# Key/value order, a fourth pair of store buffers, single second-norm scalings and zeros by GpSimd in a hybrid diffusion layer on 8 cores

**Profile.** The page is one execution under the profiler, slowest core; times in us unless marked ns, Lnnn a source line. Parts: engine busy times, 40 slices in busy tenths (PEclk is TensorE's granted clock), DMA queues, the critical chain, the costliest instruction groups (busy, mean ns, idle before and its releaser), DMA issues.

```text
span 827.0 us, 14235 instructions; the slowest of 8 cores (820.5 to 827.0 us)
## 1 busy us (share of the span) xinstructions
PE 736.0 (89%) x4670; PEld 422.2 (51%) x4740; DVE 474.4 (57%) x714; ACT 360.4 (44%) x614; POOL 221.4 (27%) x246
## 2 busy tenths in 40 slices
PE   0288799797879999999898989999999999999997
PEld 0244355354545555565666455556655556544443
DVE  2145564458746755653435598888888888311112
ACT  1155455585374454422424474555556655200000
POOL 4144200230100000015141723433333333223330
PEclk9999799998799999999899999999999999999999
DMA  8999822196496876229537652932222222213111
GB/s 158 196 265 244 197 53 52 18 138 105 78 158 119 142 132 111 52 46 213 144 59 191 117 102 47 153 58 52 52 52 52 52 40 52 51 52 90 71 70 64
DMA packets 31146, 84.65 MB, mean 102 GB/s; under 512 B 7010, under 2 KB 16610, under 8 KB 25444
## 3 DMA queue, kind: packets, MB, share of 16 engines
q0 software_dynamic: 18432, 70.85, 46.1%
q1 hardware_dynamic: 12644, 12.89, 5.1%
HBM read 128.89 MB, written 10.49 MB: 169 GB/s over the span
## 4 chain that ended last, share of the span: by engine, by line
PE 76%; DMA 6%; DVE 6%; issue 5%; ACT 4%; POOL 1%; DVEq 0%; ACTq 0%; POOLq 0%; SPq 0%
PE ps L826 17%; PE ps L845 14%; PE ps L830 9%; PE ps L737 6%; PE ps L763 4%; PE ps L789 3%; DMA sb_xin<-xp 3%; DMA nv<-sb_vf 3%; PE ps L750 3%; PE ps L626 2%; PE ps L701 2%; PE ps L604 2%; PE ps L615 2%; PE ps L716 2%; PE ps L680 2%
## 5 line engine op out<-in xcount | busy, mean ns | idle before, releaser
L1039 DVE SCALAR_TENSOR_TENSOR sb_tab<-ps,sb_cvec,sb_tab 128x510 f32<-128x510 f32 (+1 forms) x264 | 196.1, 748 | 31.0 <-ACT sb_tab L1023 13.0
L826 PE MATMUL ps<-sb_hT_p,sb_ring 128*128 128x512 bf16 x682 | 151.3, 379 | 1.8 <-DVE sb_tab L1039 0.5
L1023 ACT ACTIVATE sb_tab<-ps,sb_cvec 128x512 f32<-128x512 f32 x132 | 102.4, 777 | 94.6 <-PE ps L826 61.5
L491 POOL TENSOR_TENSOR sb_actT<-sb_tab 128x512 bf16<-128x512 f32 x66 | 83.8, 1270 | 147.8 <-ACT sb_tab L1004 147.8
L845 PE MATMUL ps<-sb_ring,sb_actT 128*128 128x512 bf16 x517 | 113.4, 379 | 0.6
L826 PEld LDWEIGHTS ps<-sb_hT_p,sb_ring 128*128 128x128 bf16 x704 | 68.6, 98 | 78.9 <-issue 0.8
L845 PEld LDWEIGHTS ps<-sb_ring,sb_actT 128*128 128x128 bf16 x528 | 51.7, 98 | 62.1
L830 PE MATMUL ps<-sb_hT_s,sb_ring 128*128 128x258 bf16 x704 | 81.0, 273 | 1.0 <-DVE sb_tab L1039 1.0
L830 PEld LDWEIGHTS ps<-sb_hT_s,sb_ring 128*128 128x128 bf16 x704 | 68.3, 97 | 14.7 <-issue 1.3
L1031 DVE TENSOR_TENSOR sb_ybuf<-ps,sb_GF 128x512 f32<-128x512 f32 x24 | 16.6, 692 | 93.3 <-PE ps L845 93.3
L947 ACT ACTIVATE sb_PT<-ps 128x514 bf16<-128x514 f32 (+1 forms) x72 | 44.3, 615 | 54.8 <-PE ps L701 54.2
(11 more groups left out here) (190 smaller groups left out, 1048.6 us busy)
## 6 DMA issues: line engine op xcount, KB each, us to landing
sb_ring<-w_mod POOLq DMA_DIRECT2D x12, 1024.0 KB, 11.9
sb_ring<-w_in POOLq DMA_DIRECT2D x11, 1024.0 KB, 18.8
sb_ring<-w_up POOLq DMA_DIRECT2D x11, 1024.0 KB, 10.2
sb_ring<-w_pn POOLq DMA_DIRECT2D x4, 1024.0 KB, 12.3
sb_xres_p<-xp POOLq DMA_DIRECT2D x8, 512.0 KB, 11.9
sb_ring<-w_down POOLq DMA_DIRECT2D x4, 1024.0 KB, 8.5
yp<-sb_ybuf SPq DMA_DIRECT2D x16, 256.0 KB, 2.0
sb_EB<-eb POOLq DMA_DIRECT2D x4, 708.0 KB, 12.1
```

The source lines that it names most:

```text
L491: e.tensor_tensor(out=dst, in0=tab[:, s, 0, :], in1=tab[:, s, 1, :], op=ALU.mult).then_inc(*inc("act.T", k))
L826: i = e.matmul(ps[:, b, :], lhsT=r[:, kc, o0:o0 + 128], rhs=hT_p[:, kc, t * 512:(t + 1) * 512], start=kc == 0, stop=kc == 7)
L1023: e.activation(out=dst, in_=src, func=AF.Identity, scale=cvc[:, ch, 1:2], bias=cvc[:, ch, 3:4]).then_inc(*inc("cv.%s0" % nm, k))
L1039: return e.scalar_tensor_tensor(out=out, in0=a, scalar=s, in1=b, op0=op0, op1=op1)
```

**Starting point.**

| what | value |
|---|---|
| time, median of 3 runs (range) | 828.49 us (827.83 to 829.34) |
| the profiled execution's own time | 828.6 us |
| its span, slowest core | 827.0 us |
| spans of the eight cores | 820.5 to 827.0 us |
| TensorE matmul busy | 736.0 us, 89% of the span |
| VectorE, ScalarE, GpSimd busy | 474.4, 360.4, 221.4 us |
| the chain that ended last, by engine | TensorE 76%, DMA 6%, VectorE 6%, issue 5%, ScalarE 4%, GpSimd 1% |

**Task.**

```python
def _layer(x, cond, attend, ...):
    sa, ca, ga, sf, cf, gf = _modulation(cond, w_mod, b_mod)
    h = _modulated_norm(x, norm_mix_g, sa, ca)
    p, q, k, v, gp, gn = _mixer_inputs(h, w_in, q_norm_g, k_norm_g)   # q and k RMS-normalised per head
    na = attend(q, k, v)                     # dense (context) or 2-D neighbourhood + cached keys (latent)
    pool = _pool_mixer(p, pool_w, pool_scale)
    x = x + ga * _merge(pool, na, gp, gn, w_pool_proj, w_na_proj, w_o)
    h = _modulated_norm(x, norm_ffn_g, sf, cf)
    x = x + gf * _conv_ffn(h, w_up, ffn_conv_w, ffn_conv_b, w_down)
    return x, k, v                           # k and v of the context tokens are outputs too
```

**Patch.** Loads are reordered: the first four token chunks now stand ahead of the second, third and fourth modulation unit, and chunks 4 to 7 ahead of the value weights. The plan of the key/value stage is reordered: the first norm is done two chunks at a time, and the prompt's value products come after the products of both groups of keys. A fourth pair of buffers for keys and for values (`kf3`, `vf3`) lies in ring slot 2, whose next weights (the pooling unit) are asked for after the stores. The zeros around the latent queries are written by GpSimd after the latent keys, no longer by VectorE in the query stage. In the late stage the four scalings of a group (NX) are spread between the evictions of the merge.

```diff
@@ -71,15 +71,14 @@
-    out = N(0, 1, 2, 3) + R(0, 3) + X(0, 1, 2, 3) + T(0, 0, 1, 2, 3) + [("MOD", 3)]
-    out += K(0) + K(1) + KR(0) + K(2) + KR(1) + N(4) + K(3) + KR(2) + N(5) + V(0) + KR(3) + R(4, 5) + N(6) + X(4, 5) + V(1) + N(7) + V(2) + K3(0) + R(6, 7)
-    out += X(6, 7) + V(3) + K3(1) + T(1, 0, 1) + K3(2) + T(1, 2, 3)
-    out += K(4) + K(5) + K3(3) + KR(4) + K(6) + KR(5) + N(8) + K(7) + KR(6) + N(9) + V(4) + KR(7) + N(10) + R(8, 10) + X(8, 9, 10) + V(5) + K3(4) + N(11) + V(6) + K3(5)
-    out += T(2, 0, 1) + N(12) + V(7) + K3(6) + T(2, 2) + N(13) + K3(7) + T(2, 3) + R(11, 13) + X(11, 12, 13)
+    out = N(0, 1) + R(0, 1) + X(0, 1) + N(2, 3) + R(2, 3) + X(2, 3) + T(0, 0, 1, 2, 3) + [("MOD", 3)]
+    out += N(4, 5) + R(4, 5) + X(4, 5) + N(6, 7) + R(6, 7) + X(6, 7) + K(0) + K(1) + KR(0) + K(2) + KR(1) + T(1, 0) + K(3) + KR(2) + T(1, 1) + KR(3) + T(1, 2, 3) + K3(0)
+    out += K(4) + K3(1) + K(5) + KR(4) + K(6) + KR(5) + N(8) + K(7) + KR(6) + V(0) + KR(7) + N(9) + R(8, 9) + K3(2) + V(1) + X(8) + K3(3) + X(9) + V(2) + N(10) + K3(4) + V(3) + N(11)
+    out += R(10, 11) + K3(5) + X(10) + T(2, 0) + V(4) + X(11) + T(2, 1) + N(12) + K3(6) + V(5) + T(2, 2) + N(13) + R(12, 13) + K3(7) + X(12) + V(6) + T(2, 3) + V(7) + X(13)
...
-        more = [N(14), N(15), N(16), R(14, 16) + X(14, 15, 16)] if g == 2 else [[]] * 4
+        more = [N(14), N(15) + R(14, 15) + X(14), X(15) + N(16), R(16, 16) + X(16)] if g == 2 else [[]] * 4
@@ -188,13 +187,14 @@
-    R = lambda a, b: [("NR", (a, b))] + [("NX", k) for k in range(a, b + 1)]
+    NX = lambda *ks: [("NX", k) for k in ks]
+    R = lambda a, b: [("NR", (a, b))]
     out = S(0, "BDAC") + S(1, "BD") + [("U", "g10")] + S(1, "AC") + [("WO", 0), ("WO", 1)] + [("U", "res%d" % t) for t in range(4, 8)] + [("NQ", 0), ("WO", 2), ("NQ", 1), ("WO", 3), ("NQ", 2)]
-    out += S(2, "BD") + [("NQ", 3)] + R(0, 3) + S(2, "AC") + S(3, "BD") + [("U", "g11"), ("T2", (0, 0)), ("T2", (0, 1))] + S(3, "AC") + [("U", "pn1"), ("T2", (0, 2)), ("WO", 4), ("T2", (0, 3)), ("WO", 5)]
-    out += S(4, "BD") + [("NQ", 4), ("WO", 6), ("NQ", 5)] + S(4, "AC") + [("WO", 7), ("NQ", 6)] + S(5, "BD") + [("U", "up0"), ("NQ", 7)] + [("U", "res%d" % t) for t in range(8, 12)] + S(5, "AC")
-    out += S(6, "BD") + R(4, 7) + S(6, "AC") + S(7, "BDAC") + [("T2", (1, i)) for i in range(4)] + [("U", "up1"), ("WO", 12), ("U", "up2"), ("WO", 8), ("NQ", 12)] + R(12, 12)
+    out += S(2, "BD") + [("NQ", 3)] + R(0, 3) + NX(0) + S(2, "A") + NX(1) + S(2, "C") + NX(2) + S(3, "BD") + NX(3) + [("U", "g11"), ("T2", (0, 0)), ("T2", (0, 1))] + S(3, "AC") + [("U", "pn1"), ("T2", (0, 2)), ("WO", 4), ("T2", (0, 3)), ("WO", 5)]
+    out += S(4, "BD") + [("NQ", 4), ("WO", 6), ("NQ", 5)] + S(4, "AC") + [("WO", 7), ("NQ", 6)] + S(5, "BD") + [("U", "up0"), ("NQ", 7)] + R(4, 7) + [("U", "res%d" % t) for t in range(8, 12)] + S(5, "A") + NX(4) + S(5, "C") + NX(5)
+    out += S(6, "BD") + NX(6) + S(6, "A") + NX(7) + S(6, "C") + [("T2", (1, 0))] + S(7, "BD") + [("T2", (1, 1))] + S(7, "AC") + [("T2", (1, i)) for i in (2, 3)] + [("U", "up1"), ("WO", 12), ("U", "up2"), ("WO", 8), ("NQ", 12)] + R(12, 12) + NX(12)
     for k in range(8, 12):
-        out += ([("WO", k + 1)] if k < 11 else []) + [("NQ", k)] + R(k, k)
+        out += ([("WO", k + 1)] if k < 11 else []) + [("NQ", k)] + R(k, k) + NX(k)
@@ -267,6 +267,7 @@
+    kf3, vf3 = sb("kf3", [128, 8, 2, 64], F32, R0_ + 16384), sb("vf3", [128, 8, 2, 64], F32, R0_ + 20480)
@@ -328,8 +330,9 @@
-    kfc = lambda c: kf[:, (c // 2) % 3, :, c % 2, :]
-    vfq = lambda q: vf2[:, :, :, :] if q % 3 == 2 else vf01[:, q % 3, :, :, :]
+    kfq = lambda q: kf3[:, :, :, :] if q == 3 else kf[:, q, :, :, :]
+    kfc = lambda c: kfq(c // 2)[:, :, c % 2, :]
+    vfq = lambda q: (vf2, vf3)[q - 2][:, :, :, :] if q > 1 else vf01[:, q, :, :, :]
@@ -365,27 +368,31 @@
-        for u in (0, 1, 2, 3):
-            x_load(u)
-            mod_unit(u, u)
+        for c, u in ((0, None), (1, 0), (2, None), (3, 1), (None, 2), (None, 3)):
+            if c is not None:
+                x_load(c)
+            if u is not None:
+                mod_unit(u, u)
...
             e.dma_start(out=flat(R[4][:, 4 * half:4 * half + 4, :]), in_=w_in[2, :, 2048 * half:2048 * half + 2048]).then_inc(*dma("k%d" % half))
+        for c in range(4, 8):
+            x_load(c)
         in_unit("v", 0, 3, ("V.mm", 16))
-        for c in range(4, 15):
+        for c in range(8, 15):
             x_load(c)
...
         x_load(16)
         in_unit("q", 1, 1, ("Q.mm", (3, 3)))
-        in_unit("p", 2, 0, ("PS.mm", 3))
         for step, c in kv_plan:
             if step == "K":
                 e.wait_ge(*at("K.n", c))
-                if c >= 6:
-                    e.wait_ge(*at("nk%d" % (c // 2 % 3), c // 2 - 3))
+                if c == 6:
+                    for f in ring.take("ring2", ("kv3",), (("nk3", 3), ("nv3", 3), ("K.kb", 7), ("V.cp", 7)))[1]:
+                        e.wait_ge(*at(*f))
@@ -395,15 +402,23 @@
+        in_unit("p", 2, 0, ("PS.mm", 3))
         mod_unit(6, 3)
+
         e.wait_ge(*at("n.tr", (4, 3)))
         e.wait_ge(*at("K.tr", 7))
-        for q in range(1, 4):
-            e.wait_ge(*at("nv%d" % (q % 3), q))
+        for q in range(4):
+            e.wait_ge(*at("nv%d" % q, q))
         p16 = pT_p[:, :, :, :].rearrange("p g s c -> p (g s) c")
         e.memset(p16[:, :, 0:8], 0.0).then_inc(*inc("P.pad0"))
         e.memset(p16[:, :, 264:272], 0.0).then_inc(*inc("P.pad"))
         mod_unit(7, 0)
+        e.wait_ge(*at("P.pad"))
+        e.wait_ge(*at("KS.mm", (4, 3)))
+        for q in range(4):
+            e.wait_ge(*at("nk%d" % q, q))
+        for o in range(2):
+            e.memset((Q_s, Q1_s)[o][64 - 64 * o:128 - 64 * o, :, 0:514], 0.0).then_inc(*inc("Q.zero", o))
         mod_unit(8, 3)
@@ -1142,9 +1157,8 @@
                 e.wait_ge(*at("V.mm", c))
-                if c >= 6:
-                    e.wait_ge(*at("nv%d" % (c // 2 % 3), c // 2 - 3))
-                    e.wait_ge(*at("V.cp", c - 6))
+                if c == 6:
+                    e.wait_ge(*at("mod.mm", 2))
@@ -1163,13 +1177,9 @@
                 if k == (0, 2):
-                    for q in (1, 2, 3):
-                        e.wait_ge(*at("nk%d" % (q % 3), q))
+                    e.wait_ge(*at("Q.zero", 1))
                 if j >= 2 and t < 2:
                     e.wait_ge(*at("S.mm", (j - 2, 3)))
-                if k == (0, 2):
-                    for o in range(2):
-                        e.memset((Q_s, Q1_s)[o][64 - 64 * o:128 - 64 * o, :, 0:514], 0.0)
```

More of the change, by code:

```diff
@@ L310, in _write_program @@
     tiles = [k for step, k in ffn_plan if step == "F"]
+    norm_ends = [k[1] for step, k in kv_plan if step == "NR"]
     gn = lambda g: 4 if g < 2 else 3
@@ L1106, in norm_x @@
         def norm_x(c):
-            e.wait_ge(*at("rs", ("n", next(b for b in (3, 5, 7, 10, 13, 16) if c <= b))))
+            e.wait_ge(*at("rs", ("n", next(b for b in norm_ends if c <= b))))
             ts(xh[:, c % 8, :], xat(c), st_x[:, c:c + 1], ALU.mult).then_inc(*inc("n.xh", c))
@@ L1346, in store_k @@
             e.wait_ge(*at("K.g", 2 * q + 1))
-            e.dma_start(out=nk[q].rearrange("h (p t) d -> p h (t d)", t=2), in_=kf[:, q % 3, :, :, :].rearrange("p h t d -> p h (t d)")).then_inc(*dma("nk%d" % (q % 3), q))
+            e.dma_start(out=nk[q].rearrange("h (p t) d -> p h (t d)", t=2), in_=kfq(q).rearrange("p h t d -> p h (t d)")).then_inc(*dma("nk%d" % q, q))
         def store_v(q):
             e.wait_ge(*at("V.vf", 2 * q + 1))
-            e.dma_start(out=nv[q].rearrange("h (p t) d -> p h (t d)", t=2), in_=vfq(q).rearrange("p h t d -> p h (t d)")).then_inc(*dma("nv%d" % (q % 3), q))
+            e.dma_start(out=nv[q].rearrange("h (p t) d -> p h (t d)", t=2), in_=vfq(q).rearrange("p h t d -> p h (t d)")).then_inc(*dma("nv%d" % q, q))
         for q in range(4):
```

**Forecast.** The prediction took TensorE's path as the bound, before and after. Its terms, 2 + 4 + 2 + 4 + 3 = 15 us, taken from 828.5 us gave 813.5 us, range 805 to 822.

**After the run.** Run time went down by 1.5%.

The changed kernel takes 816.6 us, 11.7 us less than the 828.2 us of before on the same chip; the ratio is 0.9854 with a 95% interval of 0.9838 to 0.9869.

The account below looks back on a forecast made before the run.

Parts of the forecast that it names:

- one term of 8 us: Key/value stage: 2 us from an earlier start, 4 us of idle time and 2 us of clock.
- First keys 2 us earlier by loading chunk 3 sooner: Start of the kernel: chunk 3 lands near 40 us against 42, its transposes done before the last modulation unit; about 2 us.
- 4 us of idle time and 2 us of clock won in the key/value stage by the fourth pair: Between 80 and 100 us: a fourth buffer pair ends the seventh value chunk's 26 us store wait; 4 us idle, 2 clock.
- The values taken out of the gap cost some of that: Key/value stage: keys first moves about 7 us of value products from a gap, so prompt transposes wait for normalisation there.
- The clock term of 2 us there: Key/value stage, clock 0.75 between 80 and 100 us: sixteen products take 5.28 us, later 2.62; 2 us won.
- The zeros, 4 us: Query buffers: GpSimd zeroes them in the preceding key/value phase, ending TensorE's 4.3 us wait for VectorE; 4 us off.
- The single scalings, 3 us: Late stage: 6.5 us of waits are two runs of four scalings ahead of an eviction; taken singly, about 3 us won.
- The rival: TensorE runs dry after the first block of keys, and the pooling weights come too late, about 831 us: Key/value stage: values behind all keys, stores later, pooling weights arriving after the queries; about 831 us; chance of slower 0.05.

**Why the prediction was right in its total and wrong in one of its parts.**

The main cause of the measured 11.7 us is two groups of waits taken from TensorE behind the key/value stage, together with the lower clock that followed them: the zeros of the query buffers, worth 7.1 us (with VectorE writing them again the kernel took 823.6 us instead of 816.6), and the runs of four scalings in the late stage, worth 4.6 us (with the old late plan 821.2 us). The two add up to 11.7 us, all of it. Each was undone alone; both together were not. Reordering the key/value stage and its fourth pair of buffers are worth nothing: with the old order and four pairs the time is 816.2 us, with the new order and three pairs 815.6 us. The old order with three pairs, beside the new zeros and the new late plan, was not run; that it would take the same is worked out from these.

The forecast was 15 us less than before, 813.5 us. That the measured time came within its range, 805 to 822, is in part luck: one term of 8 us was not there, and two others were too small. Step by step, as the prediction had it:

- *First keys 2 us earlier by loading chunk 3 sooner.* Right: 46.3 to 44.0 us on the median core. But the 2.3 us went no further. In the new order the steps of the key norm, which begin behind chunk 7 (it lands at 52.36 us on the slowest core), stand ahead of evictions that the next transposes need, and the second block of prompt keys starts only at 64.56 us.
- *4 us of idle time and 2 us of clock won in the key/value stage by the fourth pair.* This is the step that failed. The stage ended 1.6 us later. The prediction read the link of 26 us in the chain of waits, a store, as a wait of the seventh value chunk, and took it for what held the stage. VectorE waited for that store for only 2.6 us on the slowest core and for 0 to 2.2 us on the others, and for most of those 2.6 us TensorE had value products to do. Of the 5.9 us for which TensorE was idle from 80 to 100 us on that core, 3.1 lay ahead of this wait: 2.2 us for a ScalarE eviction of keys that stood behind key roots and squares of chunks 8 to 10, and 0.9 us for VectorE's scalings, which had waited 1.1 us for the same ScalarE queue. With the store wait gone in the old order, GpSimd's products ran into the scalings, 3.48 us instead of 2.08, and the first latent key started at 95.2 us instead of 94.2. With GpSimd made to wait until the scalings were done, that kernel took 814.4 us, 1.8 less.
- *The values taken out of the gap cost some of that.* The prediction saw it, and it is the other half of the miss: in the changed kernel the gap between the two blocks of prompt keys holds 7.0 us of waits, most of them for evictions and not for the normalisation that the prediction named, and the values follow later, some of them at nearly half the pace. From the first prompt key to the first latent key TensorE takes a median of 53.1 us, before 47.6. The latent keys and values behind it run better, 36.4 us instead of 37.6.
- *The clock term of 2 us there.* It rested on sixteen products of 5.28 us on the slowest core. On five of the eight cores the same products took 2.76 us before, and after the change all eight cores have 2.76 us; but eight value products ahead of them now take 3.0 to 3.6 us on every core, where they take 1.89 at the full clock (before, eight value products took 3.2 to 3.4 us on six cores). So the lower clock mostly moved to other products.
- *The zeros, 4 us.* Right in mechanism, too small in size: the wait of 4.3 us is followed by products at the lower clock (3.57 us for eight where they take 1.90; granted clock 0.74 over 10 us), and the two together are worth 7.1 us.
- *The single scalings, 3 us.* The same miss in size: the idle time that they save TensorE is 2.6 us, close to the forecast, but the sum had no term for the clock. Behind the old waits of 3.8 and 2.7 us the clock falls on all eight cores, and the same products take 3.7 us longer (core 0). The stage is 6.4 us shorter on the median core, and 4.6 us of that show in the time.
- *The rival: TensorE runs dry after the first block of keys, and the pooling weights come too late, about 831 us.* The first half came about, as the 7.0 us of waits show; the second did not, and in the changed kernel TensorE never waits for the pooling weights.

By the times, 8 us forecast in the key/value stage and not found, against 3.1 us and 1.6 us too little for the zeros and the scalings, leave the 3.3 us by which the forecast gain of 15 us exceeds the measured 11.7.

**What to carry to other kernels.**

A long link in the chain of waits is not a price: look up how long the waiting engine really stood still at its end (2.6 us here, of a link of 26), and what TensorE was doing meanwhile, before a buffer is added for it. A wait of TensorE costs more than its length where its clock falls afterwards; price it by the products behind it, on more than one core. And a wait that looks useless may keep VectorE and GpSimd out of each other's way, so see what will run side by side once it is gone.

**What the runs showed of the hardware.**

Two fills of 64x2056 bfloat16 zeros took GpSimd 3.67 us together and VectorE 1.77 us each, so GpSimd was hardly slower at this. VectorE's scalings of 128x1024 from float32 to bfloat16 took 0.69 us each alone and 1.16 us beside GpSimd's products (3.48 us for three), and those products 1.72 instead of 1.27 us. Waits of TensorE of 3.8 and 2.7 us in the late stage were followed by a fall of the granted clock on all eight cores (on one core 0.50 and 0.70 in the 4 us in which they ended); one of 1.8 us in the place of the first was not.
